# The remainders of the output projection's weights: subtracted on GpSimd instead of VectorE

## The chip, the core and the metric

The kernel runs on one core of a Trainium2 chip. The metric is the device time of one execution, in microseconds (us). The engines are TensorE (PE, with its weight loads as PEld), VectorE (DVE), ScalarE (ACT), GpSimd (POOL) and SyncE (SP, which here only issues transfers).

## What is computed

One inference step of a two-layer decoder over 512 prompt tokens and 32 sample tokens (8 requests of 4 tokens), width 1024. Layer 0 mixes tokens by retention and by attention over a memory of 256 tokens; layer 1 by forgetting attention over paged keys and by the same kind of memory attention. In both layers the two results are joined and multiplied by the output projection `w_o`, then comes a layer norm and a mixture of 32 experts:

```python
for l in range(DEPTH):
    ...   # tok: retention (l = 0) or forgetting attention (l = 1)
    mem_out = memory_attention(mq.reshape(B, L, MEM_HEADS, MEM_HD), mem_k[l], mem_v[l]).reshape(B, L, MEM_W)
    mixed = jnp.concatenate([tok, mem_out.astype(x.dtype)], axis=-1) @ w_o[l]
    x = layer_norm(DEEPNORM_ALPHA * x + mixed, ln1_g[l], ln1_b[l])
    ffn = hierarchical_moe(x, w_group[l], b_group[l], w_route[l], b_route[l], w_up[l], w_down[l])
    x = layer_norm(DEEPNORM_ALPHA * x + ffn, ln2_g[l], ln2_b[l])
```

## The kernel before

Everything is float32. A large product is made of three products of rounded numbers (type fp32r): each factor a is split into a rounded part a_r and a remainder a - a_r, and `split_product` (L842 to L844) adds a_r·b_r, a_r·b_lo and a_lo·b_r in the accumulator. For the output projection the weights of a layer are eight slices `k` of 128 rows by 1024 columns. They land in `weight_ring` (`wo_v`). ScalarE rounds slice after slice into `expert_weights_r` (`wo_r`, L1727, semaphore `wo_r`). VectorE then subtracts the rounded slice from the raw one and writes the remainder over the raw slice (`wo_lo`, L2257, semaphore `wo_lo`).

Each engine has one program, in the order in which it is written; semaphores tie them together.

- **TensorE** runs `mem_attention` (turns of the prompt's memory attention at L924, values at L936, the sample keys' turns at L946, the sample logits at L954), then `project_and_route`. Its first step is `project_tile(l, 0, (0,))`: the first 128 tokens, the first 512 columns. For each of the eight slices it waits for `wo_lo` (L1033) and issues three matmuls. All other half tiles follow without that wait; between them stand the sample's weights (L991), its values (L1001) and its columns (L1009), the turns of the normalised rows (L836) and the router (L1018).
- **ScalarE** in layer 0 rounds two slices in `mem_prompt` and six at the start of `mem_sample`; in layer 1 it rounds all eight in one go in `mem_prompt`, before it copies the first turned attention weights (L1797). `mix_rounded` (L1732) rounds a token tile of the other factor.
- **VectorE** runs `mem_prompt` (copies of turned weights L2198, row maxima L2181 and L2183, the division by the row sums L2187 and L2188), then `mix_remainder(l, 0)` (L2262) and `weights_remainder(l, 0, 4)`, then `mem_sample`: the sample's maxima (L2217, L2219), `weights_remainder(l, 4, KD)`, the sample's sums (L2222) and `mix_remainder(l, 1)`. Just ahead of this in layer 1 it ends the sample part of the forgetting attention: for each of four groups a product with a mask (L2693), a reduction (L2696), a scaling (L2697) and a copy (L2698), then the queries for the memory attention (L2170, L2173).
- **GpSimd** multiplies retention queries by decays in layer 0 (L730 to L751), writes the retention states out (L757, L760), and then runs `dispatch(0)`, which writes the normalised rows to memory (L689) and gathers and scatters the rows of the experts. In layer 1 it prepares masks and bias rows (L783 to L802) and goes on to `dispatch(1)`.
- **SyncE** issues nearly all loads. The weights of the first expert pair are issued behind `sp.wait_ge(S("wo_mm"), 10 * (l + 1))`, which is the end of the output projection's last half tile (L507).

Of the kernel before, what the change touches and what calls it, by code (L numbers as in the profile page):

```python
# [19 lines left out]
ALU = mybir.AluOpType  # L20
# [5 lines left out]
KD = D // P  # L26
# [102 lines left out]
def build(nc, x_prompt, x_sample, mem_prompt, state_ret, cache_fox_k, cache_fox_v, cache_fox_logf, cache_mem_k,  # L129
# [7 lines left out]
    def S(name):  # L137
        if name not in sems:
            sems[name] = ctx.enter_context(nc.semaphore(name))
        return sems[name]  # L140

    with ctx:
# [31 lines left out]
        def view(t, at, *shape, rows=(0, P)):  # L174
            n = int(np.prod(shape))
            v = t[rows[0]:rows[1], at:at + n]
            if len(shape) == 2:
                v = v.rearrange("p (a b) -> p a b", a=shape[0])
            elif len(shape) == 3:
                v = v.rearrange("p (a b c) -> p a b c", a=shape[0], b=shape[1])  # L180
            return v

        def C(name, rows=P):
            lo, hi = CONST[name]
            return const_t[0:rows, lo:hi]

        def bank(b, lo=0, hi=512, rows=(0, P)):
            return ps[rows[0]:rows[1], b * 512 + lo:b * 512 + hi]
# [138 lines left out]
        wo_v = view(ring, 0, KD, D)  # L327

        wo_r, wo_lo = view(big_r, 0, KD, D), view(ring_r, 0, KD, D)
# [346 lines left out]
        def _(pool):  # L676
            def gather(l, tokens, landed):
                pool.indirect_dma_start(xg, None, xs[l], bass.IndirectOffsetOnAxis(tokens, 0), bounds_check=TOK - 1,  # L678
                                        oob_is_err=False).then_inc(landed, 16)

            def scatter(rows, landed):
                pool.indirect_dma_start(ys, bass.IndirectOffsetOnAxis(rows, 0), yb, None, bounds_check=2 * TOK - 1,  # L682
                                        oob_is_err=False).then_inc(landed, 16)

            def dispatch(l):

                for i in range(NT):
                    pool.wait_ge(S("x_ready"), NT * 2 * l + i + 1)
                    pool.dma_start(xs[l][P * i:P * i + ROWS[i]], X[0:ROWS[i], i]).then_inc(S("xs_out"), 16)  # L689
                nc.gpsimd.memset(xg, 0.0).then_inc(S("pool_zero"), 1)  # L690
                pool.wait_ge(S("slots"), 3 * l + 1)
                pool.wait_ge(S("xs_out"), 80 * (l + 1))
                pool.wait_ge(S("pool_zero"), 3 * l + 1)
                s = l * PAIRS
                gather(l, slot_tok[:, 0:1], S("xg_in"))
                pool.wait_ge(S("xg_free"), s + 2)
                gather(l, slot_tok[:, 1:2], S("xg_in"))
                for i in range(PAIRS):
                    if i + 2 < PAIRS:
                        pool.wait_ge(S("xg_free"), s + i + 3)  # L700
                        gather(l, slot_tok[:, i + 2:i + 3], S("xg_in"))
                    pool.wait_ge(S("y_ev"), s + i + 2)
                    scatter(slot_to[:, i:i + 1], S("y_out"))
                more = pool.value_load(lists[0:1, 16:17], min_val=0, max_val=MORE)
                with pool.If(more > 0):
                    pool.wait_ge(S("slots"), 3 * l + 3)
                    with pool.Fori(0, more) as x:
                        pool.wait_ge(S(f"more_step{l}"), x * 9 + 1)
                        nc.gpsimd.tensor_copy(idx_now, slot_tok[:, bass.ds(x + PAIRS, 1)])
                        nc.gpsimd.tensor_copy(to_now, slot_to[:, bass.ds(x + PAIRS, 1)]) \  # L710
                            .then_inc(S(f"more_step{l}"), 1)
                        pool.wait_ge(S(f"more_step{l}"), x * 9 + 2)
                        pool.sem_inc(S("more_gathers"), 1)
                        gather(l, idx_now, S(f"more_x{l}"))
                        pool.wait_ge(S(f"more_step{l}"), x * 9 + 9)
                        pool.sem_inc(S("more_gathers"), 1)
                        scatter(to_now, S(f"more_out{l}"))
                        pool.wait_ge(S(f"more_out{l}"), x * 16 + 16)
                        pool.sem_inc(S(f"more_step{l}"), 1)
                pool.sem_inc(S("rows_done"), 1)  # L720


            def mem_outputs(l):
                pool.wait_ge(S("mkv_ev"), (4, 7)[l])
                for out, lo in ((mem_k_p, 0), (mem_v_p, MW)):
                    pool.dma_start(out[l, 0].rearrange("(t p) h d -> p t (h d)", p=P), memkv[:, l, :, lo:lo + MW]) \
                        .then_inc(S("small_out"), 16)

            def decayed_queries(n):
                nc.gpsimd.tensor_tensor(qd[n % 2], qT[:, :, P * n:P * n + P],  # L730
                                        C("qdecay").rearrange("p (h t) -> p h t", h=RH), ALU.mult).then_inc(S("pool_q"), 1)

            def spread(a, *shape):
                return a.broadcast_to(list(shape))

# [22 lines left out]
            for h in range(RH):  # L758
                pool.wait_ge(S("rst"), 2 * ST + h + 1)
                pool.dma_start(ret_sample[0, :, h].rearrange("b d e -> d b e"),  # L760
                               st_s[h].rearrange("p (b e) -> p b e", b=DB)).then_inc(S("st_out"), 16)
            dispatch(0)
            mem_outputs(1)

# [25 lines left out]
            def by_row(a, *shape):  # L790
                return a.broadcast_to(list(shape))
# [10 lines left out]
            nc.gpsimd.tensor_copy(negp_rows.rearrange("p g b (h t) -> p (g b h) t", t=DS),  # L802
                                  by_row(negp.rearrange("p g c -> p (g c)").unsqueeze(2), P, PG * DB * FH, DS)) \
                .then_inc(S("qbd"), 1)
            dispatch(1)

            pool.wait_ge(S("x_out"), 16 * NT)
# [1344 lines left out]
        def _(dve):  # L2152
            v = nc.vector
# [37 lines left out]
            def mem_prompt(l):  # L2191
                n0 = ST * l

                def copy(i):
                    dve.wait_ge(S("mp_t"), 2 * (n0 + i) + 2)
                    if n0 + i:
                        dve.wait_ge(S("mp_o"), n0 + i)
                    v.tensor_copy(mprT[:, 4:8, :], bank(5).rearrange("p (n t) -> p n t", n=4)) \  # L2198
                        .then_inc(S("mp_c2"), 1)

                copy(0)
                mem_scale(l, 1)
                if l == 0:
                    sample_gate()
                mem_top(l, 2)
                copy(1)
                mem_scale(l, 2)
                mem_top(l, 3)
                copy(2)
                mem_scale(l, 3)  # L2210
                copy(3)
                mix_remainder(l, 0)
                weights_remainder(l, 0, 4)

            def mem_sample(l):
                dve.wait_ge(S("ms_l"), DB // 2 * (l + 1))
                link(v.tensor_reduce(mx[:, 0:2], ps[:, 0:1024].rearrange("p (g t) -> p g t", g=2)[:, :, 0:ML],  # L2217
                                     AX.X, ALU.max))
                v.tensor_scalar(nmx[:, 0:2], mx[:, 0:2], -1.0, None, ALU.mult).then_inc(S("ms_step"), 1)  # L2219
                weights_remainder(l, 4, KD)  # L2220
                dve.wait_ge(S("ms_step"), 8 * l + 2)
                link(v.reciprocal(rsum[:, 0:2], esum[:, 0:2]))  # L2222
                mix_remainder(l, 1)
                dve.wait_ge(S("ms_step"), 8 * l + 5)
                link(v.tensor_tensor(mhead, bank(3).rearrange("p (n d) -> p n d", d=MD),
                                     bc(C("mem_head").unsqueeze(2), [P, 2 * MH, MD]), ALU.mult))
                for g in range(2):
                    last = v.tensor_reduce(mres[:, g, 0, :], mhead[:, MH * g:MH * g + MH].rearrange("p h d -> p d h"),
                                           AX.X, ALU.add)
                link(last)  # L2230
                link(v.tensor_tensor(mres[:, :, 1, :], mres[:, :, 0, :], bc(rsum[:, 0:2].unsqueeze(2), [P, 2, MD]),
                                     ALU.mult))
                v.tensor_copy(mres[:, :, 0, :], mres[:, :, 1, :]).then_inc(S("ms_step"), 1)
# [10 lines left out]
            def split_chunk(m):  # L2244
# [3 lines left out]
                for half in range(2):  # L2248
# [1 line left out]
                    k = slice(4 * half, 4 * half + 4)  # L2250
                    v.tensor_tensor(w_lo(m)[:, k, :], w_raw(m)[:, k, :], w_r(m)[:, k, :], ALU.subtract) \  # L2251
                        .then_inc(S("w_lo"), 1)

            def weights_remainder(l, k0, k1):
                for k in range(k0, k1):
                    dve.wait_ge(S("wo_r"), KD * l + k + 1)
                    v.tensor_tensor(wo_lo[:, k, :], wo_v[:, k, :], wo_r[:, k, :], ALU.subtract).then_inc(S("wo_lo"), 1)  # L2257

            def mix_remainder(l, i):
                dve.wait_ge(S("mix_r"), NT * l + i + 1)  # L2260
# [475 lines left out]
```

## Time and profile before

| | |
|---|---|
| runs | 1350.9, 1357.0, 1358.38 us (median 1357.0) |
| profiled execution | 1347.66 us, of which its span is 1346.0 |
| TensorE busy | 1189.2 us (88%) |
| VectorE busy | 472.1 us (35%) |
| GpSimd busy | 113.4 us (8%) |

A timeline row gives the start, the time from the start of the row's first instruction to the end of its last, the engine, the line, what is written from what, the shape and the count; in brackets stands the idle time before it and what ended it. The chain of waits gives the start and length of each piece on the way back from the last instruction. A row of grouped instructions gives busy time and the mean of one in ns. In a row of windows the columns are: length, then busy time and count of PE, PEld, DVE, ACT and POOL, the granted clock of TensorE as a share of 2.4 GHz, the share of the DMA engines, and GB/s.

### The profile page before, as it was taken

How to read it: one execution, taken by the hardware profiler on the slowest of the kernel's cores; microseconds unless marked ns; L12 is line 12 of the kernel's file. 1: busy time of each engine (PE TensorE's matmuls, PEld its weight loads, DVE VectorE, ACT ScalarE, POOL GpSimd, SP SyncE). 2: the span in 40 equal slices, each digit the busy share in tenths (PEclk: the TensorE clock that was granted, in tenths of full speed). 3: DMA queues.
4: the chain of work that ended last, by engine and by line, in shares of the span. 5: the costliest groups of instructions: out<-in, count | busy, mean ns of one | idle time of the engine just before them, and what ended most of it. 6: DMA issues, size and time to landing. Idle time of an engine off the chain costs nothing.

```text
span 1346.0 us, 17724 instructions
## 1 busy us (share of the span) xinstructions
PE 1189.2 (88%) x7087; PEld 776.4 (58%) x7087; DVE 472.1 (35%) x1000; ACT 380.4 (28%) x785; POOL 113.4 (8%) x138
## 2 busy tenths in 40 slices
PE   7999998699999877788999998799899999787783
PEld 6999897568644422233779984473686544333231
DVE  2662217657630000001931208726667400000006
ACT  4021324841112211111333316733421122111114
POOL 0000003100011111100300110000000011111100
PEclk9999999999799999988999998998999899999887
DMA  8132132841699999996421406166403999999953
GB/s 336 48 110 91 51 98 72 286 157 47 281 379 406 424 426 425 426 415 239 139 94 48 179 25 192 52 214 196 160 32 156 390 402 416 426 425 426 425 220 147
DMA packets 101170, 318.99 MB, mean 237 GB/s; under 512 B 23246, under 2 KB 56158, under 8 KB 76522
## 3 DMA queue, kind: packets, MB, share of 16 engines
q1 hardware_dynamic: 88154, 287.63, 54.9%
q0 software_dynamic: 12944, 30.36, 5.9%
q8 instruction: 50, 0.82, 0.2%
q14 instruction: 22, 0.18, 0.0%
HBM read 302.23 MB, written 31.44 MB: 248 GB/s over the span
## 4 chain that ended last, share of the span: by engine, by line
PE 57%; DMA 23%; DVE 13%; ACT 4%; issue 2%; SPq 1%; DVEq 0%; POOLq 0%; ACTq 0%
DMA weight_ring<-in_w_up_dram 19%; PE ps L842 9%; PE ps L844 9%; PE ps L843 9%; PE ps L1124 8%; PE ps L1146 3%; PE ps L821 2%; DVE work L2652 2%; DVE small L2658 1%; DMA work<-stream_rows,ints 1%; PE ps L863 1%; SPq L507 1%; PE ps L1103 1%; PE ps L1209 1%; PE ps L1580 1%
## 5 line engine op out<-in xcount | busy, mean ns | idle before, releaser
L2447 DVE TENSOR_TENSOR work<-ps,work 128x256 f32<-128x256 f32 x32 | 13.6, 425 | 412.7 <-ACT work L1888 412.7
L1124 PE MATMUL ps<-weight_ring,work 128*64 128x512 f32 x512 | 120.5, 618 | 25.6 <-DMA weight_ring<-in_w_up_dram 25.5
L1124 PE MATMUL ps<-expert_weights,work 128*64 128x512 f32 x448 | 107.7, 630 | 22.3 <-DMA expert_weights<-in_w_up_dram 22.3
L844 PE MATMUL ps<-mix_cols_r,weight_ring_r 128*128 128x272 f32 x352 | 101.8, 289 | 0.0
L1124 PEld LDWEIGHTS ps<-weight_ring,work 128*64 128x64 f32 x512 | 41.3, 141 | 103.2 <-issue 76.9
L1124 PEld LDWEIGHTS ps<-expert_weights,work 128*64 128x64 f32 x448 | 34.7, 143 | 94.0 <-issue 57.9
L843 PE MATMUL ps<-weight_ring_r,mix_cols_r 128*128 128x384 f32 x256 | 86.3, 337 | 0.0
L1888 ACT ACTIVATE work<-ps 128x256 f32<-128x256 f32 x32 | 12.3, 383 | 245.9 <-PE ps L1124 245.9
L1898 ACT ACTIVATE work<-ps,small 128x512 f32<-128x512 f32 x64 | 40.5, 683 | 123.4 <-PE ps L1146 119.9
L1146 PE MATMUL ps<-mix_cols,work 128*64 128x512 f32 x256 | 58.5, 597 | 9.1 <-DVE work L2449 7.3
L1146 PE MATMUL ps<-expert_weights,work 128*64 128x512 f32 x240 | 58.5, 597 | 9.1 <-DVE work L2449 7.3
L842 PE MATMUL ps<-expert_weights_r 128*128 128x512 f32 (+1 forms) x160 | 64.8, 405 | 1.7 <-DVE weight_ring_r L2257 1.6
L844 PEld LDWEIGHTS ps<-mix_cols_r,weight_ring_r 128*128 128x128 f32 x352 | 66.3, 188 | 0.0
L842 PE MATMUL ps<-mix_cols_r,weight_ring_r 128*128 128x272 f32 x208 | 61.5, 296 | 1.8 <-DVE weight_ring_r L2251 1.8
L843 PE MATMUL ps<-weight_ring_r,expert_weights_r 128*128 128x512 f32 (+1 forms) x160 | 63.0, 393 | 0.0
L844 PE MATMUL ps<-expert_weights_r,mix_cols_r 128*128 128x512 f32 (+1 forms) x160 | 62.9, 393 | 0.0
L843 PE MATMUL ps<-x_cols_r,weight_ring_r 128*128 128x272 f32 x208 | 60.0, 288 | 0.0
L678 POOL DMA_INDIRECT work<-stream_rows,ints x32 | 32.7, 1021 | 263.3 <-PE ps L1103 239.8
L821 PE MATMUL ps<-const 128*128 128x512 f32 x94 | 52.7, 713 | 1.8 <-DVE ints L2454 1.8
L2251 DVE TENSOR_TENSOR weight_ring_r<-weight_ring,weight_ring_r 128x1536 fp32r<-128x1536 f32 (+1 forms) x18 | 28.7, 1636 | 63.8 <-ACT weight_ring_r L1723 34.8
L682 POOL DMA_INDIRECT expert_rows<-work,ints x32 | 32.1, 1003 | 203.5 <-ACT work L1898 197.9
L1876 ACT ACTIVATE work<-ps 128x512 f32<-128x512 f32 x64 | 34.7, 595 | 50.9 <-PE ps L1103 50.9
(481 smaller groups left out, 2286.5 us busy)
## 6 DMA issues: line engine op xcount, KB each, us to landing
weight_ring<-in_w_up_dram SPq DMA_DIRECT2D x64, 1024.0 KB, 17.8
expert_weights<-in_w_up_dram SPq DMA_DIRECT2D x56, 1024.0 KB, 17.7
mix_cols<-in_w_down_dram SPq DMA_DIRECT2D x32, 1024.0 KB, 21.0
expert_weights<-in_w_down_dram SPq DMA_DIRECT2D x30, 1024.0 KB, 21.1
weight_ring<-in_w_in_a_dram SPq DMA_DIRECT2D x8, 1536.0 KB, 6.3
weight_ring<-in_w_kv_shared_dram SPq DMA_DIRECT2D x4, 1536.0 KB, 8.9
expert_weights<-expert_rows SPq DMA_DIRECT2D x6, 1024.0 KB, 8.6
weight_ring<-in_w_o_dram SPq DMA_DIRECT2D x3, 1536.0 KB, 6.9
```

Of the source, the lines that this page charges most:

```text
L678: pool.indirect_dma_start(xg, None, xs[l], bass.IndirectOffsetOnAxis(tokens, 0), bounds_check=TOK - 1, oob_is_err=False).then_inc(landed, 16)
L682: pool.indirect_dma_start(ys, bass.IndirectOffsetOnAxis(rows, 0), yb, None, bounds_check=2 * TOK - 1, oob_is_err=False).then_inc(landed, 16)
L821: mm(bank(b), ident, const_t[:, 0:512], start=True, stop=True)
L842: mm(o, a_r, b_r, start=(k == 0), stop=False)
L843: mm(o, a_r, b_lo, start=False, stop=False)
L844: return mm(o, a_lo, b_r, start=False, stop=(k == KD - 1))
L1124: last = mm(bank(0, rows=(t.start, t.stop)), xgT[:, k, t], up[j][k], start=(k == 0), stop=(k == KD - 1))
L1146: last = mm(bank(4 + half, rows=(t.start, t.stop)), hid_cols[:, f, t], down[j][:, f, 512 * half:512 * half + 512], start=(f == 0), stop=(f ...
L1876: last = af(xgT[:, 4 * half:4 * half + 4, :], bank(2 + half).rearrange("p (k n) -> p k n", k=4), ACT.Copy)
L1898: last = af(yb[:, 512 * half:512 * half + 512], bank(4 + half), ACT.Copy, scale=wslot[:, i:i + 1])
L2251: v.tensor_tensor(w_lo(m)[:, k, :], w_raw(m)[:, k, :], w_r(m)[:, k, :], ALU.subtract) \
L2652: last = v.scalar_tensor_tensor(rows[:, i, 0:w], bank(b, o, o + w), cq[:, i, h:h + 1], fnb[:, h % 2, 0:w], ALU.add, ALU.add)
```

## The change

`weights_remainder` goes from VectorE's program to GpSimd's, as one loop over the eight slices of a layer in the order in which ScalarE rounds them. In layer 0 it stands behind the output of the retention states and ahead of `dispatch(0)`, in layer 1 behind the bias rows and ahead of `dispatch(1)`. Operands, places and semaphores are the same.

```diff
+            def weights_remainder(l):
+                for k in range(KD):
+                    pool.wait_ge(S("wo_r"), KD * l + k + 1)
+                    nc.gpsimd.tensor_tensor(wo_lo[:, k, :], wo_v[:, k, :], wo_r[:, k, :], ALU.subtract) \
+                        .then_inc(S("wo_lo"), 1)
...
                                st_s[h].rearrange("p (b e) -> p b e", b=DB)).then_inc(S("st_out"), 16)
+            weights_remainder(0)
             dispatch(0)
...
+            weights_remainder(1)
             dispatch(1)
...
                 mix_remainder(l, 0)
-                weights_remainder(l, 0, 4)
...
                 v.tensor_scalar(nmx[:, 0:2], mx[:, 0:2], -1.0, None, ALU.mult).then_inc(S("ms_step"), 1)
-                weights_remainder(l, 4, KD)
                 dve.wait_ge(S("ms_step"), 8 * l + 2)
...
-            def weights_remainder(l, k0, k1):
-                for k in range(k0, k1):
-                    dve.wait_ge(S("wo_r"), KD * l + k + 1)
-                    v.tensor_tensor(wo_lo[:, k, :], wo_v[:, k, :], wo_r[:, k, :], ALU.subtract).then_inc(S("wo_lo"), 1)
```

In GpSimd's program of layer 0, `out_dram` are the retention states, `weight_ring_r` the remainders and `stream_rows` the normalised rows. Before:

```order
L757 DMA out_dram<-expert_weights 128x6x128 [waits rst]
L760 DMA out_dram<-weight_ring 128x8x128 [waits rst] x4
L760 DMA out_dram<-x_cols 128x8x128 [waits rst] x2
L689 DMA stream_rows<-x_rows 128x1024 [waits x_ready] x4
L689 DMA stream_rows<-x_rows 32x1024 [waits x_ready]
```

The same place now:

```order
L763 DMA out_dram<-expert_weights 128x6x128 [waits rst]
L766 DMA out_dram<-weight_ring 128x8x128 [waits rst] x4
L766 DMA out_dram<-x_cols 128x8x128 [waits rst] x2
L736 TENSOR_TENSOR weight_ring_r<-weight_ring,expert_weights_r 128x1024 [waits wo_r] x8
L689 DMA stream_rows<-x_rows 128x1024 [waits x_ready] x4
L689 DMA stream_rows<-x_rows 32x1024 [waits x_ready]
```

Eight subtractions have come in ahead of the rows of `dispatch(0)`; in layer 1 the same eight stand ahead of `dispatch(1)`.

In VectorE's program at the end of `mem_prompt` and in `mem_sample`, layer 0; `mix_cols_r` are the remainders of the token tiles, `small` the maxima and sums. Before:

```order
L2198 COPY work<-ps 128x512 [waits mp_o,mp_t]
L2262 TENSOR_TENSOR mix_cols_r<-mix_cols,expert_weights_r 128x8x128 [waits mix_r]
L2257 TENSOR_TENSOR weight_ring_r<-weight_ring,expert_weights_r 128x1024 [waits wo_r] x4
L2217 TENSOR_REDUCE small<-ps 128x2 [waits ms_l]
L2219 TENSOR_SCALAR small<-small 128x2 [waits dve_c]
L2257 TENSOR_TENSOR weight_ring_r<-weight_ring,expert_weights_r 128x1024 [waits wo_r] x4
L2222 RECIPROCAL small<-small 128x2 [waits ms_step]
L2262 TENSOR_TENSOR mix_cols_r<-mix_cols,expert_weights_r 128x8x128 [waits mix_r,dve_c]
```

The same place now:

```order
L2206 COPY work<-ps 128x512 [waits mp_o,mp_t]
L2263 TENSOR_TENSOR mix_cols_r<-mix_cols,expert_weights_r 128x8x128 [waits mix_r]
L2224 TENSOR_REDUCE small<-ps 128x2 [waits ms_l]
L2226 TENSOR_SCALAR small<-small 128x2 [waits dve_c]
L2228 RECIPROCAL small<-small 128x2 [waits ms_step]
L2263 TENSOR_TENSOR mix_cols_r<-mix_cols,expert_weights_r 128x8x128 [waits mix_r,dve_c]
```

The two groups of four are gone from VectorE, here and at the same place of layer 1; nothing else on any engine has moved.

## Rows read from the trace of the kernel before

**Rows 1.** The chain of waits, layer 0, around the first half tile:

```profile
277.81 2.36 DVE weight_ring_r L2257 x2
280.97 4.54 DVE weight_ring_r L2257 x4
285.56 0.50 PE ps L842
```

**Rows 2.** Timelines of ScalarE and VectorE, layer 0:

```profile
276.73 5.78 ACT L1727 ACTIVATE expert_weights_r<-weight_ring 128x1024 fp32r<-128x1024 f32 x6
...
285.61 1.22 DVE L2262 TENSOR_TENSOR mix_cols_r<-mix_cols,expert_weights_r 128x1024 fp32r<-128x1024 f32 x1
```

**Rows 3.** The SyncE queue's waits, 240 to 620 us (total, times, longest):

```profile
SPq L507 <- PE ps L844: 69.2, 1, 69.2
```

**Rows 4.** Groups of GpSimd's instructions by shape, whole span:

```profile
L751 POOL TENSOR_TENSOR weight_ring<-weight_ring,const 128x1536 f32<-128x1536 f32 x1 | 2.7, 2746 | 0.0
L802 POOL COPY ln_gb<-small 128x768 f32<-128x768 f32 x1 | 0.8, 822 | 0.1
L741 POOL TENSOR_TENSOR expert_weights<-expert_weights,const 128x192 f32<-128x192 f32 x1 | 0.5, 525 | 0.0
```

**Rows 5.** Timeline of GpSimd, layer 0, before and after its idle stretch:

```profile
217.26 1.82 POOL L730 TENSOR_TENSOR x_cols<-expert_weights,const 128x768 f32<-128x768 f32 x1 [4.12 <-PE ps L1301]
...
308.23 0.56 POOL L689 DMA_DIRECT2D stream_rows<-x_rows  x1 [62.91 <-DVE x_rows L2278]
```

**Rows 6.** Timeline of TensorE, layer 1, first and second half tile, first matmul of a slice:

```profile
964.13 0.50 PE L842 MATMUL ps<-expert_weights_r 128*128 128x512 f32 x1
969.73 0.50 PE L842 MATMUL ps<-expert_weights_r 128*128 128x512 f32 x1 [0.17 <-DVE weight_ring_r L2257]
...
970.89 0.48 PE L842 MATMUL ps<-expert_weights_r 128*128 128x512 f32 x1
975.81 0.39 PE L842 MATMUL ps<-expert_weights_r 128*128 128x512 f32 x1
```

**Rows 7.** Timelines of ScalarE, VectorE and TensorE, layer 1, from the rounding on:

```profile
933.81 7.68 ACT L1727 ACTIVATE expert_weights_r<-weight_ring 128x1024 fp32r<-128x1024 f32 x8
945.99 0.47 ACT L1768 ACTIVATE work<-ps,small 128x256 f32<-128x256 f32 x1
...
935.73 0.25 DVE L2697 TENSOR_SCALAR work<-work,small 128x64 f32<-128x64 f32 x1
936.65 0.96 DVE L2693 TENSOR_TENSOR work<-ps,const 128x768 f32<-128x768 f32 x1 [0.44 <-PE ps L1647]
937.65 1.53 DVE L2696 TENSOR_REDUCE work<-work 128x64 f32<-128x768 f32 x1
940.15 0.74 DVE L2173 COPY mem_queries<-mix_cols 64x32 f32<-64x32 f32 x4
940.92 0.69 DVE L2198 COPY work<-ps 128x512 f32<-128x512 f32 x1
941.86 1.22 DVE L2188 TENSOR_TENSOR work<-work,small 128x1024 f32<-128x1024 f32 x1
944.26 0.17 DVE L2183 TENSOR_SCALAR small<-small 128x4 f32<-128x4 f32 x1
...
942.02 1.15 PE L936 MATMUL ps<-work,mem_kv 128*64 128x128 f32 x16 [2.20 <-ACT work L1797]
```

**Rows 8.** Timeline of VectorE, layer 0, beside the GpSimd row at 217.26:

```profile
217.88 0.68 DVE L2573 SCALAR_TENSOR_TENSOR expert_weights<-expert_weights,ps 128x128 f32<-128x128 f32 x3 [0.40 <-PE ps L1306]
```

**Rows 9.** Groups of VectorE's copies, 250 to 520 us:

```profile
L2233 DVE COPY work<-work 128x128 f32<-128x128 f32 x1 | 0.2, 226 | 0.0
L2372 DVE COPY work<-work 128x32 f32<-128x32 f32 x1 | 0.2, 183 | 0.0
```

**Rows 10.** Windows of 4 us in layer 0:

```profile
356.00:360.00 4.00, 2.34 (x12) 2.23 (x11) 3.42 (x23) 0.36 (x1) 0.00 (x0) 0.50 1.02 422
368.00:372.00 4.00, 4.00 (x23) 2.73 (x21) 0.00 (x0) 0.00 (x0) 0.00 (x0) 0.80 1.01 424
```

## The prediction

> **What bounds the kernel now.** I read the chain of waits first, since TensorE is busy for 88% of the span and everything else lies beside it or in its gaps. At the start of the output projection of layer 0 the chain leaves TensorE: it goes from ScalarE's roundings to VectorE's subtractions, and from the last of these, which ends at 285.51, to TensorE's eighth slice at 285.56 [rows 1]. So here the remainder of slice k is what ends last, slice by slice. The timelines give the paces. ScalarE rounds six slices in 5.78 us and, in layer 1, eight in 7.68, thus one in 0.95 [rows 2, 7]; a single one lasts 5.78 - 5 x 0.95 = 1.03, so the first of the six ends at 277.76. VectorE subtracts a slice in about 1.2 us (two in 2.36) [rows 1].
>
> What follows is tied to this. The weights of the first expert pair are issued only when the projection has ended: SyncE's queue waited 69.2 us for its last matmul [rows 3]. From there on both the experts' matmuls and the stream of weights start from the projection's end, so I find no slack that would swallow a shift, and count a delay of TensorE here in full to the end of the program. The same holds in layer 1.
>
> In layer 1 the picture at the start is another one. All eight slices are rounded from 933.81 on [rows 7], thirty us before TensorE wants them at 964.13. VectorE comes to them late, and TensorE gets its eighth slice at 969.73. In the second half tile, where nothing is waited for, the eighth slice begins 975.81 - 970.89 = 4.92 after the first; counted from 964.13 that is 969.05. The stall in layer 1 is thus 0.7 us, no more [rows 6].
>
> **The change, part by part.**
>
> *Taken from VectorE:* sixteen subtractions, some 1.2 us each. In layer 1 this removes the stall: -0.7 us. What is late next there is TensorE itself. In layer 0 VectorE is free earlier for the sample's maxima and for the second token tile's remainder, which begins at 285.61 [rows 2]; TensorE wants neither before its first half tile has ended, so that brings nothing.
>
> *Added to GpSimd:* sixteen subtractions of 128x1024 with two operands in SBUF. GpSimd is idle from the last decay product at 217.26, but for the transfers of the states, to the first row of the dispatch at 308.23 [rows 5]; the eight of layer 0 end before that, so nothing queued behind them is late by itself. For the price I take GpSimd's own products of two plain tensors: 0.525 us for 192 columns [rows 4] and 1.82 for 768 [rows 5]. That is (1.82 - 0.525)/576 = 2.25 ns a column and 0.09 fixed, so 1024 columns take 2.39 us. The bounds: a product of 1536 columns whose operands repeat took 2.746 [rows 4], pro rata 1.83 for 1024; the product of 768 pro rata gives 2.43. I take 2.39, since its rows have operands of the same kind. The rounded output type is in no GpSimd row; I leave its cost at nothing.
>
> *Layer 0.* The first two slices are early. From 277.76 the other six follow at 2.39 instead of at the pace of rounding: 277.8 + 6 x 2.39 = 292.1, against 285.5. TensorE's eighth slice is late by **6.6 us** (3.3 at a price of 1.83, 6.9 at 2.43).
>
> *The two engines side by side.* This is the unknown. Beside a GpSimd product, VectorE's instructions with one operand in SBUF and one in the accumulator go on undisturbed: three of them took 0.68 us while the product of 217.26 took its usual 1.82 [rows 5, 8]. That is the lower end, nothing. But what will now lie beside the subtractions is of two other kinds. One has two operands in SBUF (L2188, L2262). The other copies or scales from SBUF to SBUF, and such copies move a column in (226 - 183)/96 = 0.45 ns [rows 9], against 0.69/512 = 1.35 ns at most from the accumulator [rows 7]: VectorE fetches more at a time there. GpSimd in turn needs 2.25 ns a column with two operands where a copy of 768 columns needs 0.822 us in all, 1.07 a column [rows 4]: it fetches them one after the other. No row shows these kinds side by side. The upper end is that they take turns: VectorE waits for the subtraction that runs, and the next subtraction waits for VectorE. I take the upper end, since the undisturbed row is of a kind that fetches one column per result from SBUF and all of the new neighbours fetch two.
>
> The Trainium skill (SBUF — State Buffer, section "Who interferes with whom") says that VectorE instructions with two SBUF inputs, and copies and scalings in its two-port mode, exclude a GpSimd instruction that reads SBUF, whole instruction by whole instruction. It also says that one with a single SBUF input doesn't; there the row above agrees, and of the rest no run here shows anything yet. By this rule the sum would be the one with turns, against the row's sum without.
>
> With turns, in layer 0 a scaling (0.17, as its like in layer 1 [rows 7]) and the second tile's remainder (1.22 [rows 2]) step in between the six: 6.6 + 1.4 = **8.0 us**.
>
> With turns, in layer 1 [rows 7], the first slice is rounded at 933.81 + 1.03, and subtraction 1 runs from 934.9 to 937.3. VectorE's scaling, wanted at 935.73, waits for it, then takes 0.25. Subtraction 2 follows, then the copy of 64 columns (0.2 by [rows 9]), then 3 and, because mask product and reduction (0.96 + 1.53) last a little longer than one subtraction, 4 as well. Then scaling, 5, copy, 6. VectorE's four copies of queries (0.74) and the copy of turned weights (0.69) thus end at 934.9 + 6 x 2.39 + 2 x 0.25 + 2 x 0.2 + 0.74 + 0.69 = 951.6, not at 941.61. That copy is what TensorE's 942.02 waits for, together with ScalarE's, so it is 9.6 late. The division at 941.86 would now come at 951.85, meets subtraction 7 (950.9 to 953.3) and ends at 954.5 instead of 943.08; the maxima's scaling, 1.2 after that at 955.7, meets the eighth (954.5 to 956.9) and ends at 957.1. ScalarE's next step, at 945.99 before, comes at 957.1: **11.1 us late**. Afterwards GpSimd has nothing left to subtract.
>
> **Sum.** 8.0 + 11.1 - 0.7 = +18.4 us. On the profiled execution that is 1347.66 + 18.4 = 1366.1; this execution lies 9.3 under the median of the runs, and I put the sum on the median: 1357.0 + 18.4 = **1375.4 us**.
>
> **Rivals.**
>
> *No turns.* The engines don't mind each other; the order of events is that of the sum without its second part: 6.6 - 0.7 = +5.9, 1362.9 us (1359.6 with the price of 1.83). For it speaks the undisturbed row; against it, that all the new neighbours are of another kind.
>
> *The clock falls on top.* In layer 0 TensorE is to stand still for two thirds of 14 us. At another place of the trace it ran at half its clock (1.2 GHz) for three whole windows from 356 to 368 and for two fifths of the next [rows 10]; such a fall just behind the stall would cost 12 x 0.5 + 4 x 0.2 = 6.8 us more: 1382.2.
>
> *Not slower: GpSimd keeps the pace.* If a subtraction costs what a copy does, 1.07 x 1024 = 1.10 us, the last remainder of layer 0 comes 1.1 after the last rounding, 276.73 + 5.78 = 282.51, thus at 283.6 and not 285.5. With layer 1 that is -1.9 - 0.7 = -2.6, 1354.4 us. It decides from 277.8 + 6d = 285.5 + 0.7 on, d = 1.40 us. Against it: every GpSimd row with two operands is dearer, 1.83 at the least.
>
> *The change doesn't act* can't be: the order shows eight subtractions in each layer on GpSimd and none on VectorE.
>
> **How the numbers follow.** Turns 0.50, no turns 0.30, the clock on top 0.12, the quick GpSimd 0.05, and 0.03 for a dearer output type or another mishap above. The range reaches from no turns at the low price, 1359.5, to the clock on top, 1383; this also covers turns in which several subtractions go ahead of VectorE at once. What a measurement of this kernel can tell from no change is about 0.5%, 6.8 us: 1350.2 to 1363.8. No turns is mostly inside (0.26) and the quick GpSimd too (0.04), so 0.30 for the same, 0.68 for slower, 0.02 for faster.
>
> **What the changed profile would show.** The price: GpSimd's subtractions start 2.4 us apart in layer 0 where nothing steps in. Layer 0: TensorE's eighth slice begins near 293.5 (292 without turns), with the chain of waits on GpSimd for some 14 us. Turns: beside the subtractions of layer 1, VectorE's scalings and copies of 64 columns last or wait up to 2.4 us where they took 0.25, and the first half tile of layer 1 begins near 983 (964 + 8.0 + 11.1); without turns it begins near 971, the delay of layer 0 later, and its stall is gone. I am wrong if the first weights of the experts are issued as early as before, if a subtraction lasts under 1.4 us, or if VectorE waits for GpSimd in layer 1 but TensorE doesn't come later for it.

## The result, and the profile after

The changed kernel took 1379.3 us in the median, beside 1353.95 for the kernel before in the same comparison: 1.018 times as long, with a 95% interval from 1.0141 to 1.0222, which is 24.5 us more (19.1 to 30.1). The forecast was 1375.4 us, with a range of 1359.5 to 1383.0.

| | before | after |
|---|---|---|
| median of the runs, us | 1353.95 | 1379.3 |
| profiled execution, us | 1347.66 | 1372.99 |
| its span, us | 1346.0 | 1371.3 |
| layer 0: first half tile to first row of the dispatch, us | 30.36 | 39.66 |
| layer 1: first division to first row of the dispatch, us | 60.24 | 72.97 |

The two last lines are a way to cut the traces, used all through what follows. The stage of layer 0 runs from the first matmul of the projection's first half tile (277.87 before, 278.11 after) to the first transfer of a normalised row on GpSimd (308.23 [rows 5], then 317.77). The stage of layer 1 runs from the first division of the memory attention's weights (932.08, then 941.74) to the same transfer of that layer (992.32, then 1014.71). Together the stages contain all that the change touches, but for the first two subtractions of layer 0 (272.53 to 277.20), which run ahead of the first stage. The stages grew by 9.3 and 12.7 us, 22.0 together of the 25.3 by which the two profiled executions differ. The other 3 us lie in stretches that the change leaves alone. These differ by several us from profile to profile, in part with the granted clock: in the ten traces of this document the stretch ahead of the first stage lasted from 277.9 us (clock 0.99) to 283.9 (0.95), and the stretch between the two stages from 618.9 (0.96) to 630.7 (0.94). The profiled execution of before lies 6.3 us below its kernel's median.

**GpSimd.** The tile's answer for the remainders, after (shortest, median and longest in ns, then the first and last start), and then the timeline of GpSimd:

```profile
L736 POOL TENSOR_TENSOR weight_ring_r<-weight_ring,expert_weights_r x16: 2327/2353/3342, 272.5 to 960.8; 128x1024 fp32r<-128x1024 f32 x16
```

```profile
278.09 14.95 POOL L736 TENSOR_TENSOR weight_ring_r<-weight_ring,expert_weights_r 128x1024 fp32r<-128x1024 f32 x6 [0.89 <-ACT expert_weights_r L1735]
317.77 0.58 POOL L689 DMA_DIRECT2D stream_rows<-x_rows  x1 [24.73 <-DVE x_rows L2279]
...
944.62 18.50 POOL L736 TENSOR_TENSOR weight_ring_r<-weight_ring,expert_weights_r 128x1024 fp32r<-128x1024 f32 x8 [125.85 <-ACT expert_weights_r L1735]
```

A subtraction lasts 2.35 us in the median, against VectorE's 1.2 [rows 1]. One of the sixteen lasted 3.34, of which more below. The eight of layer 1 follow each other without a gap, 2.31 apart.

**Layer 0.** What was VectorE's piece in the chain of waits [rows 1] is now GpSimd's; these are the same places of the chain, after:

```profile
277.06 0.96 ACT expert_weights_r L1735
278.09 14.96 POOL weight_ring_r L736 x6
293.10 0.79 PE ps L850
```

The six late slices take 14.96 us, and the eighth slice of TensorE begins at 293.10, where it began at 285.56. TensorE's timeline shows the pace at which it is fed. A line of this view is the start, the duration, the engine, the line, the operation with its tiles, and in brackets the idle time before it with what ended it:

```profile
288.46 0.80 PE L850 MATMUL ps<-expert_weights_r 128*128 128x512 f32 x1 [2.31 <-POOL weight_ring_r L736]
289.06 0.63 PE L851 MATMUL ps<-weight_ring_r,expert_weights_r 128*128 128x512 f32 x1
289.49 0.63 PE L852 MATMUL ps<-expert_weights_r,mix_cols_r 128*128 128x512 f32 x1
290.78 0.80 PE L850 MATMUL ps<-expert_weights_r 128*128 128x512 f32 x1 [0.67 <-POOL weight_ring_r L736]
...
293.10 0.79 PE L850 MATMUL ps<-expert_weights_r 128*128 128x512 f32 x1 [0.66 <-POOL weight_ring_r L736]
```

Three matmuls of a slice, then idle time, and each time GpSimd ends it. The matmuls here last 0.63 us, where the same ones of layer 1 last 0.40: the clock has fallen. In the windows of the same execution (the columns are those of [rows 10]: PE, PEld, DVE, ACT and POOL busy, then the granted clock):

```profile
280.00:285.00 5.00, 1.92 (x6) 0.97 (x6) 0.97 (x3) 4.60 (x8) 5.00 (x3) 1.00 0.75 310
285.00:290.00 5.00, 2.51 (x6) 1.32 (x6) 1.21 (x1) 0.00 (x0) 5.00 (x3) 0.72 0.00 0
290.00:295.00 5.00, 3.67 (x10) 2.35 (x10) 0.00 (x0) 0.00 (x0) 3.04 (x2) 0.50 0.00 0
295.00:300.00 5.00, 5.00 (x19) 4.11 (x18) 0.00 (x0) 0.60 (x1) 0.00 (x0) 0.76 0.00 0
...
957.00:961.00 4.00, 0.00 (x0) 0.00 (x0) 3.97 (x3) 0.00 (x0) 4.00 (x3) 0.50 0.00 0
961.00:964.00 3.00, 0.00 (x0) 0.00 (x0) 2.96 (x3) 0.00 (x0) 2.12 (x1) 0.50 0.00 0
964.00:966.20 2.20, 2.03 (x17) 1.73 (x18) 2.13 (x4) 0.00 (x0) 0.00 (x0) 0.50 0.00 0
```

The granted clock goes from 1.00 to 0.50, from 2.4 to 1.2 GHz, and comes back only behind 295. From the eighth slice to the first row of the dispatch it was 308.23 - 285.56 = 22.67 us before and is 317.77 - 293.10 = 24.67 now, though nothing waits for GpSimd any more in it: the low clock behind the stall costs 2.0 us. The weights of the experts follow: SyncE's queue waits 78.5 us for the last matmul of this projection, 9.3 longer than before [rows 3], and the stretch from this stage to the next is as long as it was (623.9 us, now 624.0), so no slack takes the delay up.

**VectorE beside the subtractions.** Its timeline, first in layer 0 and then in layer 1:

```profile
278.95 1.55 DVE L2226 TENSOR_SCALAR small<-small 128x2 f32<-128x2 f32 x1
...
284.70 1.52 DVE L2263 TENSOR_TENSOR mix_cols_r<-mix_cols,expert_weights_r 128x1024 fp32r<-128x1024 f32 x1 [0.85 <-ACT expert_weights_r L1740]
...
943.87 1.50 DVE L2697 TENSOR_REDUCE work<-work 128x64 f32<-128x768 f32 x1
945.40 1.63 DVE L2698 TENSOR_SCALAR work<-work,small 128x64 f32<-128x64 f32 x1
947.07 2.27 DVE L2699 COPY work<-work 128x64 f32<-128x64 f32 x1
949.38 0.96 DVE L2694 TENSOR_TENSOR work<-ps,const 128x768 f32<-128x768 f32 x1
950.37 1.52 DVE L2697 TENSOR_REDUCE work<-work 128x64 f32<-128x768 f32 x1
951.92 2.07 DVE L2698 TENSOR_SCALAR work<-work,small 128x64 f32<-128x64 f32 x1
954.02 2.26 DVE L2699 COPY work<-work 128x64 f32<-128x64 f32 x1
956.41 0.30 DVE L2178 MEMSET mem_queries<- 128x288 f32 x1
956.74 6.61 DVE L2181 COPY mem_queries<-mix_cols 64x32 f32<-64x32 f32 x4
963.38 0.69 DVE L2206 COPY work<-ps 128x512 f32<-128x512 f32 x1
964.10 0.18 DVE L2195 RECIPROCAL small<-small 128x4 f32<-128x4 f32 x1
964.32 1.23 DVE L2196 TENSOR_TENSOR work<-work,small 128x1024 f32<-128x1024 f32 x1
```

In layer 0 the sample's scaling takes 1.55 and the second token tile's remainder 1.52 (1.22 before [rows 2]); TensorE waits for neither. The rows of layer 1 answer to [rows 7]. Scaling and copy of 64 columns, 0.25 and 0.20 us before, now take about 2 each. They follow each other without idle time, so that a wait shows here as the instruction's own duration. The four copies of queries, 0.74 before, take 6.61, and they end 0.2 us after the last subtraction (944.62 + 18.50 = 963.12). The product with the mask (0.96) and the reduction (1.52) between them are what they were, though a subtraction runs beside every one of them. The waits sum to 1.4 + 2.1 + 1.8 + 2.1 + 5.9 = 13.2 us. TensorE shows them as one gap; the releaser is not seen ("issue"), but VectorE's copy of the turned (transposed) attention weights, which the product reads, ended at 963.38 + 0.69 = 964.07:

```profile
964.17 2.00 PE L944 MATMUL ps<-work,mem_kv 128*64 128x128 f32 x16 [9.80 <-issue]
...
987.16 0.50 PE L850 MATMUL ps<-expert_weights_r 128*128 128x512 f32 x1
...
993.18 0.48 PE L850 MATMUL ps<-expert_weights_r 128*128 128x512 f32 x1
```

The product at 964.17 runs at the clock of 0.50 that the last window above shows, and lasts 2.00 us; the next of the same product, at 971.48 with the clock back, lasts 1.15. The first half tile begins 987.16 - 941.74 = 45.42 after the first division, 13.4 later than before (964.13 - 932.08 = 32.05). Its own stall is gone: from its start to that of the second half tile it is 993.18 - 987.16 = 6.02 us, where it was 970.89 - 964.13 = 6.76 [rows 6].

### The profile page after: what moved, and what is told of

Its sections match the earlier page's. It is cut to its first block, busy times and chain, and to the rows that moved or that the text cites. A ratio compares the mean times of both kernels' runs of the same rounds, so it can differ in the third digit from the quotient of the medians.

```text
span 1371.3 us, 17724 instructions
## 1 busy us (share of the span) xinstructions
PE 1202.9 (88%) x7087; PEld 783.6 (57%) x7087; DVE 469.2 (34%) x984; ACT 381.6 (28%) x785; POOL 151.6 (11%) x154
## 3 DMA queue, kind: packets, MB, share of 16 engines
q0 software_dynamic: 12944, 30.36, 5.7%
## 4 chain that ended last, share of the span: by engine, by line
PE 58%; DMA 22%; DVE 12%; ACT 3%; issue 2%; SPq 1%; POOL 1%; DVEq 0%; POOLq 0%; ACTq 0%
DMA weight_ring<-in_w_up_dram 19%; PE ps L850 9%; PE ps L852 9%; PE ps L851 9%; PE ps L1132 8%; PE ps L1154 3%; PE ps L829 2%; DVE work L2653 2%; DVE small L2659 1%; DMA work<-stream_rows,ints 1%; POOL weight_ring_r L736 1%; PE ps L871 1%; SPq L507 1%; PE ps L1111 1%; PE ps L1588 1%
## 5 line engine op out<-in xcount | busy, mean ns | idle before, releaser
L736 POOL TENSOR_TENSOR weight_ring_r<-weight_ring,expert_weights_r 128x1024 fp32r<-128x1024 f32 x16 | 38.1, 2414 | 153.7 <-ACT expert_weights_r L1735 153.7
```

The source lines that it names most:

```text
L736: nc.gpsimd.tensor_tensor(wo_lo[:, k, :], wo_v[:, k, :], wo_r[:, k, :], ALU.subtract) \
```

## The experiments

The theory: in layer 0 the price of GpSimd's subtraction is what delays TensorE; in layer 1 it is VectorE's short copies and scalings, each of which waits for a whole subtraction. The first rival: the engines don't disturb each other much and the time is lost elsewhere, in layer 0 alone or along the chain. "Stage" in what follows is the growth of one of the two stages cut above, in the profile of that run. Where layer 0 or 1 alone is on GpSimd, the other layer is as before.

### One layer at a time

```diff
-            weights_remainder(1)
             dispatch(1)
...
+                if l == 1:
+                    weights_remainder(l, 0, 4)
...
+                if l == 1:
+                    weights_remainder(l, 4, KD)
```

> GpSimd subtracts in layer 0 only; layer 1 stays as before. In the changed kernel's trace TensorE's eighth slice of layer 0 came at 293.10 against 285.56, 7.5 us late, and TensorE then ran at half clock to about 297, some 2 us more. Theory (GpSimd's pace of 2.35 us a slice, against 0.95 for the rounding, plus the clock): +9.5 us, ratio 1.007. Rival (most of the loss lies in layer 0, by a lasting fall of the clock behind the stall): +18 or more, ratio 1.013 or above.

Measured: 1.0079 times as long as before (1.0048 to 1.0110), +10.7 us. The stage of layer 0 grew by 8.7 us, that of layer 1 by nothing (60.07 against 60.24). The clock fell here too, for longer. Of its windows:

```profile
285.00:290.00 5.00, 2.85 (x9) 1.41 (x7) 1.44 (x2) 5.00 (x9) 5.00 (x3) 0.85 0.99 418
290.00:295.00 5.00, 2.69 (x6) 1.50 (x6) 1.51 (x1) 0.37 (x1) 5.00 (x3) 0.50 0.02 8
295.00:300.00 5.00, 3.67 (x9) 1.95 (x8) 0.00 (x0) 0.00 (x0) 3.81 (x2) 0.50 0.00 0
```

From the eighth slice (298.87) to the first row of the dispatch (322.97) it is 24.10 us here, 1.4 more than before.

The other half, with the same edit for layer 0 instead of 1:

> GpSimd subtracts in layer 1 only. Theory (VectorE and GpSimd take turns for whole instructions): two scalings, two copies and the four query copies beside the subtractions wait up to 2.35 us each, 13 us in all, less the 0.7 us stall that goes: +12.5 us, ratio 1.009. Rival (no turns; the loss of layer 1 in the changed kernel is left over from layer 0): -0.7 us, ratio 1.000.

Measured: 1.0123 times (1.0100 to 1.0146), +16.7 us. The stage of layer 1 grew by 12.7 us, as in the whole change, with the same waits:

```profile
942.91 1.63 DVE L2706 TENSOR_SCALAR work<-work,small 128x64 f32<-128x64 f32 x1
944.57 2.28 DVE L2707 COPY work<-work 128x64 f32<-128x64 f32 x1
...
954.23 6.61 DVE L2180 COPY mem_queries<-mix_cols 64x32 f32<-64x32 f32 x4
```

So both layers lose, layer 1 more, and the parts add up: 10.7 + 16.7 = 27.4 beside 24.5 (19.1 to 30.1) for the whole. The second part measures some 4 us more than its stage grew. Its profile has the 630.7 us stretch named above: TensorE was busy for 570.5 us in it with the 3342 matmuls that took 563.4 before, at a granted clock of 0.94 and not 0.95, although nothing was changed there. Whether the 4 us of the median have the same source isn't shown.

### The same subtractions later

Layer 1 alone, and GpSimd waits until VectorE is through with the scalings, the copies of 64 columns, the queries and the first turned weights. The eight subtractions stay, and so does their price:

```diff
+            pool.wait_ge(S("mp_c2"), ST + 1)
             weights_remainder(1)
             dispatch(1)
```

> As layer 1 only, but GpSimd begins once VectorE's first copy of turned weights of that layer is done, behind the scalings and copies of 64 columns and the query copies. What then lies beside the subtractions are three divisions with two operands in SBUF (1.22 us each), the second tile's remainder and two scalings of 4 columns. Theory (two operands in SBUF take turns too): divisions wait up to 2.35 us, their rows grow from 1.2 to as much as 3.5 us, and the first half tile is 2 to 5 us late; ratio 1.002 to 1.003. Rival (only copies and scalings take turns): divisions stay at 1.23 us, at most 1.5 us late. Both: the 10 us and more of layer 1 are gone.

Measured: 1.0038 times (1.0015 to 1.0062), +5.2 us. The stage grew by 1.7; the first half tile is 2.3 late, and its own stall of 0.7 is gone. So 11 of the 12.7 us of layer 1 come from what VectorE does beside the subtractions in that stretch, and not from a late remainder. What is left is of another kind. VectorE's timeline:

```profile
946.48 3.27 DVE L2196 TENSOR_TENSOR work<-work,small 128x1024 f32<-128x1024 f32 x1
949.66 1.21 DVE L2189 TENSOR_REDUCE small<-ps 128x4 f32<-128x1024 f32 x1
950.91 1.07 DVE L2191 TENSOR_SCALAR small<-small 128x4 f32<-128x4 f32 x1
...
954.20 1.22 DVE L2196 TENSOR_TENSOR work<-work,small 128x1024 f32<-128x1024 f32 x1
...
963.52 3.22 DVE L2272 TENSOR_TENSOR mix_cols_r<-mix_cols,expert_weights_r 128x1024 fp32r<-128x1024 f32 x1
```

and the tile's answer for GpSimd:

```profile
L736 POOL TENSOR_TENSOR weight_ring_r<-weight_ring,expert_weights_r x8: 2343/2840/3424, 946.3 to 965.6; 128x1024 fp32r<-128x1024 f32 x8
```

Products and subtractions of two operands in SBUF (the division, the remainder of the joined token tile) take turns with GpSimd as well: 3.27 and 3.22 instead of 1.22. So does a scaling of four columns, 1.07 instead of 0.17. It goes both ways. At 954.20 the division isn't held up, but subtractions now last up to 3.42, 1.1 longer than 2.34, which is nearly one such VectorE instruction (1.22). The 3.34 us subtraction of the changed kernel is the same thing in layer 0, beside the second token tile's remainder.

### Half the length

Layer 1 alone, each subtraction as two of 512 columns:

```diff
-                    nc.gpsimd.tensor_tensor(wo_lo[:, k, :], wo_v[:, k, :], wo_r[:, k, :], ALU.subtract) \
-                        .then_inc(S("wo_lo"), 1)
+                    for c in (slice(0, 512), slice(512, D)):
+                        last = nc.gpsimd.tensor_tensor(wo_lo[:, k, c], wo_v[:, k, c], wo_r[:, k, c], ALU.subtract)
+                    last.then_inc(S("wo_lo"), 1)
```

> As layer 1 only, each subtraction cut into two of 512 columns (0.09 + 512 x 2.25 ns = 1.24 us). Theory (a turn is a whole instruction, whatever its length): each of VectorE's waits is at most 1.24 us instead of 2.35; the eight in front of the first copy of turned weights add up to about 6.5 us instead of 13, and the subtractions last some us longer into the divisions (2 to 3 us more): +6 to +9 us, ratio 1.005 to 1.006. Rival (the two engines slow each other by the amount of data): the loss is that of layer 1 only, 12.5 us.

Measured: 1.0038 times (1.0017 to 1.0058), +5.2 us; the stage grew by 7.8 where whole subtractions made it grow by 12.7. The median is that of the run before, whose stage grew by 1.7 only, so this difference is read from the stages and not from the medians. VectorE's timeline:

```profile
941.04 0.54 DVE L2707 TENSOR_SCALAR work<-work,small 128x64 f32<-128x64 f32 x1
941.61 1.20 DVE L2708 COPY work<-work 128x64 f32<-128x64 f32 x1
...
945.42 1.08 DVE L2707 TENSOR_SCALAR work<-work,small 128x64 f32<-128x64 f32 x1
946.54 1.19 DVE L2708 COPY work<-work 128x64 f32<-128x64 f32 x1
...
948.18 4.41 DVE L2181 COPY mem_queries<-mix_cols 64x32 f32<-64x32 f32 x4
```

The wait is a whole GpSimd instruction: with a subtraction of 1.26 us in the median, a copy takes 1.2 and not 2.27. GpSimd's work is as long as before or a little longer (sixteen in 20.6 us). So it isn't how much GpSimd has to do that VectorE waits for, but how long each of its instructions is.

### Neighbours of another kind

If the form of VectorE's instruction decides, the waits must go when the copies are written as reductions and the subtractions stay where they are. Layer 1 alone; the scaling goes into the product with the mask, which has its other operand in the accumulator, and the copies become reductions over an axis of length one:

```diff
-                    last = v.tensor_copy(qmb[f, h // 2, 0:16 * DB].rearrange("p (b c) -> p b c", b=DB)
...
+                    last = v.tensor_reduce(qmb[f, h // 2, 0:16 * DB].rearrange("p (b c) -> p b c", b=DB)
...
+                                           mqT[f, h // 2, SEQ:TOK].rearrange("p (b t o) -> p b t o", b=DB, o=1),
+                                           AX.X, ALU.max)
...
-                link(v.tensor_scalar(fres[:, q, 1, :], fres[:, q, 0, :], rsum[:, q:q + 1], None, ALU.mult))
-                v.tensor_copy(fres[:, q, 0, :], fres[:, q, 1, :]).then_inc(S("fs_n"), 1)
+                v.tensor_reduce(fres[:, q, 1, :], fres[:, q, 0, :].unsqueeze(2), AX.X, ALU.max).then_inc(S("fs_n"), 1)
```

> GpSimd subtracts in layer 1 only, from the first rounding on, but the scalings and copies of 64 columns and the query copies beside it are written as other VectorE instructions: the scaling goes into the mask product (one operand in SBUF, one in the accumulator), the copies become reductions over an axis of one. Theory (only instructions with two operands in SBUF and copies or scalings take turns; a reduction fetches one): these reductions take what they take alone, the 13 us in front of the first copy of turned weights go, and what is left are waits of the divisions and of two scalings of 4 columns: first half tile 1 to 4 us late, ratio 1.000 to 1.003. Rival (whatever VectorE does beside a subtraction waits): +12.5 us as in layer 1 only.

Measured: 1.0013 times (0.9981 to 1.0045); the stage grew by 1.9 us. GpSimd subtracts from 942.78 to 963.40, and VectorE's timeline beside it reads:

```profile
943.65 0.22 DVE L2708 TENSOR_REDUCE work<-work 128x64 f32<-128x64 f32 x1
...
947.99 0.76 DVE L2180 TENSOR_REDUCE mem_queries<-mix_cols 64x32 f32<-64x32 f32 x4
...
949.72 3.46 DVE L2196 TENSOR_TENSOR work<-work,small 128x1024 f32<-128x1024 f32 x1
```

The same data move at the same time beside the same subtractions, and 6.61 us are 0.76. What still waits is the division with its two operands in SBUF. The rewriting by itself, on the kernel before:

> The kernel before (VectorE subtracts in both layers) with the same rewritten scalings and copies: what the rewriting alone does. All theories: within 1 us of before, ratio 0.999 to 1.001.

Measured: 1.0015 times (0.9980 to 1.0049); its stage is 0.3 us shorter than before. So the rewriting gives no gain that the run above could have borrowed.

### The clock in layer 0

Layer 0 alone, and TensorE runs one needless product (1.02 us in two matmuls) in front of each wait for a remainder from the third slice on:

```diff
+                            if l == 0 and k >= 2:
+                                keep_clock(5, 1)
                             pe.wait_ge(S("wo_lo"), KD * l + k + 1)
```

> As layer 0 only, with one needless matmul of 128x512 into a free accumulator bank ahead of the wait for each of the slices 3 to 8 of the first half tile, so that TensorE works through most of the stall. Theory (the half clock behind the stall, some 2 us of the 9 of layer 0, comes from the standing still): the granted clock stays at 1.0 from the half tile on, and the stretch from its first matmul to the first row of normalised tokens is 7 us longer than before instead of 9. Rival (the clock falls anyway, or the filling itself costs time): 9 us or more.

The stage grew by 7.3 us, 1.4 less than in the run without the fillers. Of its windows:

```profile
290.00:295.00 5.00, 3.05 (x10) 1.73 (x10) 1.53 (x1) 0.08 (x1) 5.00 (x3) 1.00 0.01 3
295.00:300.00 5.00, 4.01 (x15) 2.08 (x14) 0.00 (x0) 0.00 (x0) 3.55 (x2) 1.00 0.00 0
```

The granted clock stays at 1.00, and TensorE still waits for GpSimd from the fourth slice on (0.50 us ahead of the eighth). The eighth slice begins 15.01 us after the first matmul of the stage, against 15.00 at the low clock of the run without fillers, so there the clock changes nothing; from it to the first row it is 22.69 us, as before (22.67). So in layer 0 the stage's growth is 7.3 us of price and turns, and the rest the clock's.

The medians show less: 1.0017 times as long as before (0.9983 to 1.0052), +2.3 us and at most 7.0, so the 7.3 lie just outside. Over whole executions the granted clock was 0.9555 on average, against 0.9505 in those of before. Among these, five at 0.945 took 1360.5 to 1362.3 us and three at 0.955 or 0.956 took 1345.9 to 1349.1. By these, an estimate, a clock higher by 0.005 outside the stage would be enough for the 5 us between median and stage. Whether the needless products bring it about isn't shown.

### Both mended

The whole change with the reductions and the fillers:

> The changed kernel (GpSimd subtracts in both layers) with the rewritten scalings and copies of e5 and the filling matmuls of e7. Theory (GpSimd's pace in layer 0, turns in layer 1 and the half clock behind the stall make up the loss): 7.3 us of layer 0 and 1.9 of layer 1 are left, +9 us, ratio 1.007, so some 15 of the change's 24.5 us are gone. Rival (another cost common to both layers): ratio 1.012 or more.

Measured: 1.0036 times (1.0008 to 1.0063), +4.9 us. The theory's +9 (ratio 1.007) lies just above this interval, so its sum missed. Its stages grew by 7.3 and 3.2, 10.5 together where 9.2 were expected, and more than the median shows, as in the run before it; the average granted clock is again higher than in before's executions (0.953 against 0.948). The 3.2 hold one division that waited (2.95 instead of 1.23). By the stages 11.5 of the 22.0 us are gone, by the medians some 20 of the 24.5. No version tried was faster than the kernel before: in layer 1 there was 0.7 us to be had [rows 6], and in layer 0 GpSimd's price alone is a loss.

## Why the prediction was right or wrong

**The price** was right: 2.39 us forecast, 2.35 measured. The rounded output type, in no row of before, costs nothing that shows. The Trainium skill (GPSIMD Engine Reference, section "3.1 Elementwise — side-by-side cycle accounting") gives 4497 ns for an addition of 2048 columns, by which 1024 would take an estimated 2.25 us; the trace has 2.35.

**Layer 0, the eighth slice**, was right to 0.7 us: 8.0 late was forecast with turns, and within its stage it is 7.3 late (293.5 and 293.10 as times). The sum inside differs a little. The six subtractions take 14.95 - 6 x 2.33 = 1.0 us for VectorE's steps in between, where 1.4 was set down: the second token tile's remainder steps in, the short scaling adds nothing that shows on GpSimd.

**Turns** were right as the choice. A reduction from SBUF, or an instruction with one operand in SBUF and one in the accumulator, goes on undisturbed (1.52, 0.96); copies and scalings from SBUF to SBUF, and two operands in SBUF, wait for a subtraction. The Trainium skill (SBUF — State Buffer, section "Who interferes with whom") has whole instructions excluding each other, and reductions left out of it; the runs agree with it in the cases measured here: 2.27 us for a copy beside 2.35 us instructions, 1.20 beside 1.26 us ones, 0.22 for the reduction that moves the same 64 columns.

**Layer 1 with turns, "11.1 us late"**, is the mis-sized step of the turns. The path on which the forecast was built is not the one that ended last. It let VectorE go first with "four copies of queries (0.74)" at one turn, so that the copy of the turned weights came 10.0 late (951.6 against 941.61), and then put the rest on the division and the scaling behind it, which would meet subtractions seven and eight. What happened: three of the four copies lost a turn each, so all eight subtractions stood ahead of the copy of the turned weights, not six. From subtraction 1 to the end of that copy it took 964.07 - 944.62 = 19.45 us and not 951.6 - 934.9 = 16.7. That copy came 12.8 late (22.33 behind the first division, 9.53 before), and the division behind it met nothing any more (1.23). TensorE's product waits for this copy now, where it had waited 0.4 us longer for ScalarE [rows 7], and lasts 2.00 instead of 1.15 at the lower clock: 12.8 - 0.4 + 0.85 = 13.3, and the half tile was measured 13.4 late. The forecast for its start was 983; it was 987.16.

**The stall of layer 1** is gone, as forecast: -0.7, 13.4 to the half tile becoming 12.7 for the stage.

**The clock** was a rival with a chance of 0.12 and a price of 6.8 us. It did fall, at both places, but was dear at neither: 2.0 us in layer 0 and 0.85 in layer 1. The sum put it at nothing, so this term is missing from it. The rows that the price was taken from [rows 10] belong to a stretch of 14 us at the low clock; here only the 2.0 us by which the matmuls behind the eighth slice ended later were on the path, since those in front of it waited for GpSimd at either clock.

**The sum.** 8.0 + 11.1 - 0.7 = 18.4 was forecast. The two stages grew by 9.3 and 12.7: 1.3 more in layer 0 (clock +2.0, the eighth slice -0.7 in its own stage) and 2.3 more in layer 1. That makes 22.0; the measured 24.5 (19.1 to 30.1) holds this, and 18.4 lies just below it. That the forecast of 1375.4 comes within 4 us of 1379.3 is in part luck: the sum was put on 1357.0, and the kernel before took 1353.95 in the comparison, so the higher start hides 3 us of what the sum lacks. The chain was as forecast, with the weights of the experts late by what the projection is late (9.3 us in layer 0); of the 3.6 us by which the stages grew more than the sum, 2.85 are the clock's, and the turns make the rest (12.4 instead of 11.1 and some 0.1 more in layer 1, 0.7 less in layer 0). The rival without turns (+5.9) and the quick GpSimd fall with the first trace.

**What isn't settled:** where the medians differ from the growth of the stages. They show 2.0, 4.0 and 3.5 us more in the first three experiments, and 2.6, 5.0 and 5.6 less with the halves and in the two runs with fillers. The granted clock of stretches that nothing changed differs enough for it, but that it is the source of the differences between medians isn't shown. It wasn't tried whether a GpSimd instruction that only writes to SBUF would hold VectorE up as well.

## What to carry to other kernels

Before moving elementwise work to an idle GpSimd, list what VectorE does beside it: each short copy, scaling or two-operand step between SBUF tiles can wait for one whole GpSimd instruction, so their count times its length is an upper bound of the price (here eight such steps, 18.8 us, of which 13.2 were lost), and it can exceed the difference in speed between the two engines. If the move must be made, shorten GpSimd's instructions, start them when VectorE is in reductions or accumulator reads, or write the neighbours in such forms. A stall can also leave TensorE at the lower clock for the first matmuls behind it, as here in both layers.

## What the runs showed of the hardware, unexpectedly

Copies issued back to back lose a turn one by one when GpSimd's next instruction is ready: four copies, 0.74 us before, became 6.61. The subtractions stayed 2.31 us apart, and three of the copies waited for one each. The short copies cost GpSimd nothing that shows, while a two-operand step of 1.22 us lengthens one subtraction to 3.3 or 3.4. And with one needless product ahead of each of the last six slices the granted clock stayed at 1.00 through the stall of layer 0, where it fell to 0.50 without.
